# Eighteen early loads of a decoder layer, issued by turns on two queues instead of one

## The chip, the cores and the metric

The kernel runs on the 8 NeuronCores of one Trainium2 chip. Each core works by itself on its own 128 prompt positions and 4 sampled positions, with its own copy of all weights in its memory; the cores exchange nothing. The metric is the device time in microseconds (us) of the slowest core.

## What is computed

One decoder layer in float32 on 1024 prompt positions and 8 x 4 sampled ones, width 1024. Cut to what matters here:

```python
h = rmsnorm(x, g_mix_norm)
z = h @ w_in                     # columns: q (512) | k (128) | v (128) | B, C, h gates (3 x 512)
q, k = rope(rmsnorm(q, g_q), pos), rope(rmsnorm(k, g_k), pos)
o_attn = sliding_window_attention(q, k, v, sinks)          # window 128
o_conv = b_gate * conv3(c_gate * hc)
x = x + concat(rmsnorm(o_attn), rmsnorm(o_conv)) @ w_o
x = x + square(relu(rmsnorm(x) @ w_up)) @ w_down           # 4096 wide
x = x + sigmoid(rmsnorm(x, g_ple_norm) @ w_ple_gate) * (p @ w_ple)
```

## The kernel before

Everything is kept transposed: 128 features on the partitions, positions along the free axis. A core holds x as 8 tiles (k = 0 to 7) of 128 features x 260 positions (128 of the neighbour's halo, 128 own, 4 sampled). A matmul of the stream (line 515) takes a 128x128 block of weights and one such tile; in the profile each float32 matmul shows as two passes ("x2").

The program has one block for each engine, and each runs its own list in order; they meet only at semaphores. TensorE (PE) goes through a list of units, made at lines 68 to 94: first k and v together, for each x tile k (16 matmuls on the tile's own k/v weights), then q0 to q3, then c, h and b for j = 0 to 3, then the embedding, output, up, down and gate projections. A unit from q0 on needs one chunk of weights, 1024 columns on 128 partitions (8 blocks). Chunks are numbered in the order of their use: q0 to q3 are w0 to w3, c0 is w4, h0 is w5, b0 is w6 and so on.

**Loads.** All loads are issued by SyncE (SP), on its one DMA queue, in the order of their use. Line 335 loads `x_first` (x tile 0, its k/v weights and the gain vectors), line 337 the other seven rows `x_rest` (x tile k beside its k/v weights). The first ten chunks (`ALONE`) come one by one at line 348, each with a semaphore of its own (`alone_landed`); from there on two chunks come in one transfer (line 350), into a ring of 12 pair buffers; the wait on a free buffer (line 345) applies from the 13th pair on. Small tables are put between them (lines 338 to 341, issued at 352): `const` (the rotary tables) after w3, `attn` and `smp` after w7, and the embedding's weights later.

**Who waits for the early loads.** VectorE (DVE) scales each x tile as it lands (line 716, `h`) and adds up the squares (line 712, `x_sum`): 

```python
for k in range(KT):
    dve.wait_ge(x_landed[k], 16)
    dve.tensor_scalar(h[:, k, :], ...)          # L716
    if k > 1:
        add_squares(k - 1)                      # L712, waits for x_squared >= k
```

ScalarE (ACT) first loads its table and takes one square root of a constant (line 527), then squares each x tile as it lands (line 531, `x_sq`). PE warms up on ones (line 496), runs the k/v units as `x_landed` and `h` allow, and q0 waits for w0 (line 295). After q0's first two blocks PE sums the squares over the partitions (line 382, `norm0`), which needs all eight squares.

Of the kernel before, what the change touches and what calls it, by code (L numbers as in the profile page):

```python
# [24 lines left out]
KT = D // P  # L25
# [19 lines left out]
T = HALO + OWN + SMP  # L45
# [15 lines left out]
VEC_COLS = 48  # L61
KV_COLS = 2 * P
X_ROW = T + 2 * NM
# [53 lines left out]
ALONE = 10  # L117
# [18 lines left out]
def steps_at(table):  # L136
    at = {}
    for step, unit in table.items():
        at.setdefault(unit, []).append(step)
    return at  # L140


def layer(nc, ins, outs):
    ctx = ExitStack()
    with ctx:
# [3 lines left out]
        def place(name, shape):  # L149

            n = 4
            for s in shape[1:]:
                n *= s
            at = cursor[0]
            cursor[0] += (n + 31) // 32 * 32
            assert cursor[0] <= nc.sbuf_usable_end, (name, cursor[0] - nc.sbuf_usable_end)
            return nc.alloc_sbuf_tensor_at(name, shape, F32, offset=at)
# [8 lines left out]
        x_rows = place("x_rows", [P, VEC_COLS + KT * X_ROW])  # L166
# [76 lines left out]
        x_landed = [sem(f"x_landed{k}") for k in range(KT)]  # L243
# [4 lines left out]
        alone_landed = {c: sem(f"alone_landed{c}") for c in range(ALONE)}  # L248
# [36 lines left out]
        def chunk(c):  # L285
            return weights[:, (c // 2) % RING, c % 2, :]
# [12 lines left out]
        def wait_taken(eng, kind, n):  # L299

            if kind in "kv":
                eng.wait_ge(kv_taken[kind], 1)
            else:
                eng.wait_ge(bank_free[UNIT[kind, n] % BANKS], UNIT[kind, n] // BANKS + 1)
# [16 lines left out]
        def by_tile(a, cols):  # L321

            return a[:, cols].rearrange("p (m n) -> p m n", m=QT)

        block = ctx.enter_context(nc.Block())

        @block.sync
        def _(sp):


            def x_row(k):
                first, last = VEC_COLS + k * X_ROW if k else 0, VEC_COLS + k * X_ROW + T + KV_COLS
                return x_rows[:, first:last]

            sp.dma_start(x_row(0), ins["x_first"]).then_inc(x_landed[0], 16)  # L335
            for k in range(1, KT):
                sp.dma_start(x_row(k), ins["x_rest"][k - 1]).then_inc(x_landed[k], 16)  # L337
            small = {1: [(const_in[:, :], "const", const_landed)],
                     3: [(attn_in[:, :], "attn", attn_landed), (smp_in[:, :], "smp", attn_landed)],
                     5: [(w_p[:, 0:1024], "w_p", wp_landed[0])],  # L340
                     6: [(p[:, :], "p_t", p_landed), (w_p[:, 1024:2048], "w_p_rest", wp_landed[1])]}
            for pair in range(CHUNKS // 2):
                if pair >= RING:

                    sp.wait_ge(seg_done, CHUNK_DONE[2 * (pair - RING) + 1])
                if pair < ALONE // 2:
                    for c in (2 * pair, 2 * pair + 1):
                        sp.dma_start(chunk(c), ins["w_alone"][c]).then_inc(alone_landed[c], 16)  # L348
                else:
                    sp.dma_start(weights[:, pair % RING, :, :], ins["w"][pair - ALONE // 2]).then_inc(w_landed[pair % RING], 16)  # L350
                for dst, src, landed in small.get(pair, []):
                    sp.dma_start(dst, ins[src]).then_inc(landed, 16)

            sp.wait_ge(rope_done, 1)
            sp.dma_start(outs["k_t"], roped[:, MAIN]).then_inc(stored, 16)
            wait_taken(sp, "v", 0)
            sp.dma_start(outs["v_t"], v_z[:, MAIN]).then_inc(stored, 16)
            sp.wait_ge(u_made, 1 + 2 * CT)
            sp.dma_start(outs["u_t"], u[:, :, :]).then_inc(stored, 16)
            sp.dma_start(outs["k_old"], ins["k_old"]).then_inc(stored, 16)  # L360
            sp.dma_start(outs["v_old"], ins["v_old"]).then_inc(stored, 16)
            for n in range(KT):
                sp.wait_ge(y_made, n + 1)
                sp.dma_start(outs["y_t"][:, n, :], x2[:, n, :]).then_inc(stored, 16)
            sp.wait_ge(stored, 16 * (5 + KT))
# [156 lines left out]
        @block.scalar  # L522
        def _(act):
            at = steps_at(SIDE_AT)

            act.wait_ge(set_up, 3)
            act.activation(root[:, 0:1], eps[:, 0:1], ACT.Sqrt)
# [512 lines left out]
```

## Time and profile before

| | |
|---|---|
| time, median of 3 runs | 207.44 us (207.41 to 207.5) |
| the profiled execution: its own time | 207.17 us |
| its span on the slowest core (core 3) | 205.4 us (the eight cores: 204.3 to 205.4) |
| PE busy / PE weight loads busy | 199.8 us (97%) / 195.3 us (95%) |
| DVE / ACT / POOL busy | 78.4 / 34.4 / 29.0 us |
| moved by DMA | 55.41 MB in 11202 packets, all data on one queue (q1) |

The page cuts the span into 40 slices of 5.1 us. PE's share is 7, 9 and 8 tenths in the first three slices and 9 (90% or more) in all others but the last, where it is 3. The DMA engines moved 158, 259 and 276 GB/s in the first three slices and 319 to 357 from there until the weights are in. The span is the time from the first to the last instruction of a core; the run's own time has 1.77 us more around it.

### The profile page before, as it was taken

The page shows a single profiled execution, that of the slowest core. Times are in us where ns is not written, and L with a number is a line of the kernel's source. Part 1 is how long each engine was busy: PE and PEld are TensorE (multiplying, and loading weights), DVE is VectorE, ACT ScalarE, POOL GpSimd, SP SyncE. Part 2 cuts the span into 40 slices and gives each one's busy share as a digit, 9 for nine tenths or more (in the row PEclk, how much of TensorE's full clock was granted, in tenths as well). Part 3 has the DMA queues.
Part 4 walks back from the last instruction along what each step waited for, and adds up shares of the span by engine and source line. Part 5 has one row for each costly group of instructions (what it writes and reads, how often), then busy time and mean ns, then how long its engine had stood idle before and what let it go on. Part 6 is the DMA issues. An engine that isn't in the chain of part 4 may idle for free.

```text
span 205.4 us, 4097 instructions; the slowest of 8 cores (204.3 to 205.4 us)
## 1 busy us (share of the span) xinstructions
PE 199.8 (97%) x1697; PEld 195.3 (95%) x1697; DVE 78.4 (38%) x256; ACT 34.4 (17%) x94; POOL 29.0 (14%) x76
## 2 busy tenths in 40 slices
PE   7989999999999999999999999999999999999993
PEld 7868998999799999999999999999999999999993
DVE  1535774999465733322333332410110011011553
ACT  4311203983610410000000000000000000000421
POOL 3000152113434740000000000000110111011000
PEclk9999999999999999999999999999999999999999
DMA  6999999999999999999999999999999950000011
GB/s 158 259 276 344 326 336 340 320 357 333 337 332 327 341 340 345 325 351 327 354 340 346 341 337 332 332 349 324 319 345 337 337 211 3 0 0 3 13 54 40
DMA packets 11202, 55.41 MB, mean 270 GB/s; under 512 B 1280, under 2 KB 2832, under 8 KB 5680
## 3 DMA queue, kind: packets, MB, share of 16 engines
q1 hardware_dynamic: 11184, 55.15, 80.7%
q8 instruction: 13, 0.21, 0.4%
q14 instruction: 5, 0.04, 0.1%
HBM read 54.20 MB, written 1.08 MB: 269 GB/s over the span
## 4 chain that ended last, share of the span: by engine, by line
PE 89%; DMA 6%; SPq 2%; DVE 0%; issue 0%; ACT 0%
PE banks L515 85%; DMA weights<-in_w_alone 6%; SPq L337 1%; PE banks L415 1%; PE banks L442 1%; SPq L348 1%; PE banks L428 0%; PE banks L395 0%; PE banks L374 0%; PE banks L391 0%; PE banks L448 0%; SPq L335 0%; ACT sigm L618 0%; DVE sigm L915 0%; DVE t_scaled L906 0%
## 5 line engine op out<-in xcount | busy, mean ns | idle before, releaser
L515 PE MATMUL banks<-x1g,weights 128*128 128x132 f32 x512 | 58.0, 276 | 0.0
L515 PEld LDWEIGHTS banks<-x1g,weights 128*128 128x128 f32 x512 | 57.8, 190 | 0.0
L515 PE MATMUL banks<-sq,weights 128*128 128x132 f32 x512 | 57.8, 276 | 0.0
L515 PEld LDWEIGHTS banks<-sq,weights 128*128 128x128 f32 x512 | 57.7, 190 | 0.0
L515 PE MATMUL banks<-h,weights 128*128 128x132 f32 (+1 forms) x256 | 30.8, 279 | 1.2 <-DMA weights<-in_w_alone 1.2
L515 PEld LDWEIGHTS banks<-h,weights 128*128 128x128 f32 x256 | 29.8, 190 | 2.0 <-DMA weights<-in_w_alone 1.8
L896 DVE TENSOR_SCALAR relu<-banks 128x132 f32<-128x132 f32 x32 | 9.4, 295 | 37.7 <-PE banks L515 37.7
L612 ACT ACTIVATE x2g<-x,x_rows 128x132 f32<-128x132 f32 x8 | 3.2, 405 | 112.0 <-DVE x L902 112.0
L900 DVE TENSOR_TENSOR t_scaled<-banks,rvar 128x132 f32<-128x132 f32 x8 | 2.4, 295 | 51.4 <-PE banks L515 51.4
L515 PE MATMUL banks<-x2g,weights 128*128 128x132 f32 x128 | 14.7, 276 | 0.0
L515 PEld LDWEIGHTS banks<-x2g,weights 128*128 128x128 f32 x128 | 14.6, 190 | 0.0
L898 DVE TENSOR_TENSOR sq<-relu 128x132 f32<-128x132 f32 x32 | 9.4, 295 | 1.1
L691 POOL TENSOR_TENSOR norm_sum<-x 128x132 f32<-128x132 f32 x1 | 0.4, 405 | 63.0 <-DVE x L902 63.0
L694 POOL TENSOR_TENSOR norm_new<-x 128x132 f32<-128x132 f32 x7 | 2.8, 406 | 44.2 <-DVE x L902 44.2
L515 PE MATMUL banks<-h,x_rows 128*128 128x260 f32 x32 | 7.9, 410 | 0.0
L515 PEld LDWEIGHTS banks<-h,x_rows 128*128 128x128 f32 x32 | 6.5, 210 | 1.2 <-issue 0.2
L515 PE MATMUL banks<-mix_c,weights 128*128 128x132 f32 x64 | 7.5, 276 | 0.0
L515 PE MATMUL banks<-mix_a,weights 128*128 128x132 f32 x64 | 7.4, 276 | 0.0
L515 PEld LDWEIGHTS banks<-mix_c,weights 128*128 128x128 f32 x64 | 7.4, 190 | 0.0
L515 PEld LDWEIGHTS banks<-mix_a,weights 128*128 128x128 f32 x64 | 7.3, 190 | 0.0
L696 POOL TENSOR_TENSOR norm_sum<-norm_sum,norm_new 128x132 f32<-128x132 f32 x14 | 6.5, 463 | 1.1
L716 DVE TENSOR_SCALAR h<-x_rows 128x260 f32<-128x260 f32 x8 | 2.8, 355 | 7.7 <-DMA x_rows<-in_x_first 4.2
(160 smaller groups left out, 150.5 us busy)
## 6 DMA issues: line engine op xcount, KB each, us to landing
weights<-in_w SPq DMA_DIRECT2D x43, 1024.0 KB, 19.0
weights<-in_w_alone SPq DMA_DIRECT2D x10, 512.0 KB, 14.7
x_rows<-in_x_rest SPq DMA_DIRECT2D x7, 258.0 KB, 6.3
out_y_t<-x SPq DMA_DIRECT2D x8, 66.0 KB, 1.6
w_p<-in_w_p SPq DMA_DIRECT2D x1, 512.0 KB, 19.5
w_p<-in_w_p_rest SPq DMA_DIRECT2D x1, 512.0 KB, 18.4
x_rows<-in_x_first SPq DMA_DIRECT2D x1, 282.0 KB, 3.3
out_u_t<-u SPq DMA_DIRECT2D x1, 272.0 KB, 7.6
```

The source lines that it names most:

```text
L337: sp.dma_start(x_row(k), ins["x_rest"][k - 1]).then_inc(x_landed[k], 16)
L348: sp.dma_start(chunk(c), ins["w_alone"][c]).then_inc(alone_landed[c], 16)
L415: e = pe.matmul(banks[:, SCORE_BANKS[2 * i + g], e_ * 2 * WIN:(e_ + 1) * 2 * WIN], roped[rows, q0:q0 + OWN], roped[rows, 0:2 * WIN], start ...
L442: e = pe.matmul(banks[rows, B6, :], v_t[:, s, rows], p_t[:, g, s, :], start=(s == 0), stop=(s == 1))
L515: e = pe.matmul(bank, w, operand(kind, k), start=(i == 0 and first), stop=(last and part is None))
L612: act.activation(x2g[:, n, :], x2[:, n, :], ACT.Copy, scale=vec[:, V_PLE + n:V_PLE + n + 1])\
L694: pool.tensor_tensor(norm_new[:, n % 2, :], src[:, n, :], src[:, n, :], ALU.mult).then_inc(squared, 1)
L696: pool.tensor_tensor(norm_sum[:, :], norm_sum[:, :], norm_new[:, n % 2, :], ALU.add).then_inc(sums, 1)
L716: dve.tensor_scalar(h[:, k, :], x[:, k, :], vec[:, V_MIX + k:V_MIX + k + 1], None, ALU.mult).then_inc(h_made, 1)
L896: dve.tensor_scalar(relu[:, n % 2, :], out, 0.0, None, ALU.max).then_inc(free, 1)
L898: dve.tensor_tensor(sq[:, n, :], relu[:, n % 2, :], relu[:, n % 2, :], ALU.mult).then_inc(sq_made, 1)
L900: dve.tensor_tensor(t_scaled[:, n % 2, :], out, rvar1[:, :], ALU.mult).then_inc(free, 1)
```

## The change

Of the eighteen early loads half go to ACT's DMA queue: the x rows 1, 3, 5, 7 and the chunks w1, w3, w5, w7, w9. They stand at the head of ACT's block, ahead of its table load. SP keeps x rows 0, 2, 4, 6, the chunks w0, w2, w4, w6, w8, the small tables and all that follows. Semaphores, buffers and sizes stay as they are.

```diff
+        def x_row(k):
+            first, last = VEC_COLS + k * X_ROW if k else 0, VEC_COLS + k * X_ROW + T + KV_COLS
+            return x_rows[:, first:last]
...
         @block.sync
         def _(sp):
...
             sp.dma_start(x_row(0), ins["x_first"]).then_inc(x_landed[0], 16)
-            for k in range(1, KT):
+            for k in range(2, KT, 2):
                 sp.dma_start(x_row(k), ins["x_rest"][k - 1]).then_inc(x_landed[k], 16)
...
                 if pair < ALONE // 2:
-                    for c in (2 * pair, 2 * pair + 1):
-                        sp.dma_start(chunk(c), ins["w_alone"][c]).then_inc(alone_landed[c], 16)
+                    sp.dma_start(chunk(2 * pair), ins["w_alone"][2 * pair]).then_inc(alone_landed[2 * pair], 16)
...
         @block.scalar
         def _(act):
             at = steps_at(SIDE_AT)
+
+            for k in range(1, KT, 2):
+                act.dma_start(x_row(k), ins["x_rest"][k - 1]).then_inc(x_landed[k], 16)
+            for c in range(1, ALONE, 2):
+                act.dma_start(chunk(c), ins["w_alone"][c]).then_inc(alone_landed[c], 16)
 
             act.wait_ge(set_up, 3)
             act.activation(root[:, 0:1], eps[:, 0:1], ACT.Sqrt)
```

ACT's program from its start, before (x_rows<-in_x_rest is a load of an x row, weights<-in_w_alone that of a chunk, x_sq the squares):

```order
1 L527 ACT_TABLE_LOAD
2 L527 ACTIVATE root<-eps 128x1
3 L531 ACTIVATE x_sq<-x_rows 128x260 x8
4 L536 ACTIVATE root<-banks,eps 128x260
5 L539 ACTIVATE z_sq<-z 128x260
```

and of the change:

```order
1 L526 DMA x_rows<-in_x_rest 128x516 x4
2 L528 DMA weights<-in_w_alone 128x1024 x5
3 L531 ACT_TABLE_LOAD
4 L531 ACTIVATE root<-eps 128x1
5 L535 ACTIVATE x_sq<-x_rows 128x260 x8
6 L540 ACTIVATE root<-banks,eps 128x260
7 L543 ACTIVATE z_sq<-z 128x260
```

Nine DMA issues now stand ahead of the table load and of all eight squares; nothing behind them moved.

SP's program from its start, before:

```order
1 L335 DMA x_rows<-in_x_first 128x564
2 L337 DMA x_rows<-in_x_rest 128x516 x7
3 L348 DMA weights<-in_w_alone 128x1024 x4
4 L352 DMA const_in<-in_const 128x520
5 L348 DMA weights<-in_w_alone 128x1024 x4
6 L352 DMA attn_in<-in_attn 128x273
7 L352 DMA smp_in<-in_smp 16x134
8 L348 DMA weights<-in_w_alone 128x1024 x2
9 L350 DMA weights<-in_w 128x2048
```

and of the change:

```order
1 L335 DMA x_rows<-in_x_first 128x564
2 L337 DMA x_rows<-in_x_rest 128x516 x3
3 L347 DMA weights<-in_w_alone 128x1024 x2
4 L351 DMA const_in<-in_const 128x520
5 L347 DMA weights<-in_w_alone 128x1024 x2
6 L351 DMA attn_in<-in_attn 128x273
7 L351 DMA smp_in<-in_smp 16x134
8 L347 DMA weights<-in_w_alone 128x1024
9 L349 DMA weights<-in_w 128x2048
```

SP's list is the same without the nine loads that left it, so what follows them, the first pair of chunks among it, is nine issues nearer to the start.

## Rows read from the trace of the kernel before

**Rows 1.** Spans and granted TensorE clock of the cores.

```profile
core 0: 205.4 us, clock 1.000
...
core 3: 205.4 us, clock 0.999
```

**Rows 2.** Chain of waits, core 3: start, length, what (us).

```profile
6.03 12.86 DMA weights<-in_w_alone
```

**Rows 3.** DMA issues: count, KB of one, median us from issue to landing.

```profile
weights<-in_w_alone SPq DMA_DIRECT2D x10, 512.0 KB, 14.7
x_rows<-in_x_rest SPq DMA_DIRECT2D x7, 258.0 KB, 6.3
...
x_rows<-in_x_first SPq DMA_DIRECT2D x1, 282.0 KB, 3.3
...
const_in<-in_const SPq DMA_DIRECT2D x1, 260.0 KB, 13.6
```

**Rows 4.** Timeline of PE, core 3: start, length, engine, line, operation [idle before].

```profile
5.49 7.93 PE L515 MATMUL banks<-h,x_rows 128*128 128x260 f32 x32
14.23 0.72 PE L515 MATMUL banks<-h,weights 128*128 128x132 f32 x4 [0.81 <-DMA weights<-in_w_alone]
...
15.22 3.31 PE L515 MATMUL banks<-h,weights 128*128 128x132 f32 x28
18.94 2.07 PE L515 MATMUL banks<-h,weights 128*128 128x132 f32 x16 [0.40 <-DMA weights<-in_w_alone]
...
23.41 0.85 PE L515 MATMUL banks<-h,weights 128*128 128x134 f32 x6
```

**Rows 5.** Line L348 on core 3: w0 and w1, w2 and w3, w4 to w7.

```profile
L348 SPq DMA_DIRECT2D weights<-in_w_alone x2: 617/700/782, 4.5 to 5.2; - x2
DMA to landing us min/median/max: 9.6/9.9/10.2
...
L348 SPq DMA_DIRECT2D weights<-in_w_alone x2: 528/532/535, 6.0 to 6.6; - x2
DMA to landing us min/median/max: 12.9/13.2/13.5
...
L348 SPq DMA_DIRECT2D weights<-in_w_alone x4: 495/608/736, 7.9 to 9.8; - x4
DMA to landing us min/median/max: 14.2/15.7/17.2
```

**Rows 6.** Windows, core 3; the last three columns are PEclk, DMA share, GB/s.

```profile
5.00:6.00 1.00, 1.00 (x6) 0.90 (x5) 0.00 (x0) 0.00 (x0) 0.00 (x0) 1.00 0.75 114
11.00:13.00 2.00, 2.00 (x10) 1.62 (x9) 1.67 (x5) 0.76 (x2) 0.00 (x0) 1.00 0.91 201
16.00:24.00 8.00, 7.60 (x66) 7.32 (x65) 5.34 (x11) 0.90 (x2) 0.00 (x0) 1.00 0.99 341
```

**Rows 7.** Timeline of SP, core 3: the seven x rows after the first.

```profile
1.26 3.25 SPq L337 DMA_DIRECT2D x_rows<-in_x_rest  x7
```

**Rows 8.** PE's start on q0, and line L348 for w0 and w1, core 0.

```profile
14.98 0.61 PE L515 MATMUL banks<-h,weights 128*128 128x132 f32 x4
...
L348 SPq DMA_DIRECT2D weights<-in_w_alone x2: 643/677/711, 4.8 to 5.5; - x2
DMA to landing us min/median/max: 10.0/10.2/10.4
```

**Rows 9.** Timeline of ACT and DVE, core 3.

```profile
0.81 1.28 ACT L527 ACT_TABLE_LOAD   x1 [0.81 <-PEq L1019]
2.10 0.20 ACT L527 ACTIVATE root<-eps 128x1 f32<-128x1 f32 x1
4.15 0.74 ACT L531 ACTIVATE x_sq<-x_rows 128x260 f32<-128x260 f32 x2 [1.85 <-DMA x_rows<-in_x_first]
...
7.52 0.35 DVE L716 TENSOR_SCALAR h<-x_rows 128x260 f32<-128x260 f32 x1
7.79 0.42 DVE L712 TENSOR_TENSOR x_sum<-x_sum,x_sq 128x260 f32<-128x260 f32 x1
```

More of the change, by code:

```diff
@@ L328, in _ @@
         def _(sp):
-            def x_row(k):
-                first, last = VEC_COLS + k * X_ROW if k else 0, VEC_COLS + k * X_ROW + T + KV_COLS
-                return x_rows[:, first:last]
             sp.dma_start(x_row(0), ins["x_first"]).then_inc(x_landed[0], 16)
-            for k in range(1, KT):
+            for k in range(2, KT, 2):
                 sp.dma_start(x_row(k), ins["x_rest"][k - 1]).then_inc(x_landed[k], 16)
```

## The prediction

> **What bounds the kernel now.** First the cores: core 3 is the slowest at 205.4 us, and core 0 is as long [rows 1]. The profiled run took 207.17 us, 1.77 more than its span; the median of the three runs, 207.44, is 0.27 above it. Next the chain of waits on core 3: a load of a chunk, issued at 6.03, holds everything for 12.86 us, until 18.9 [rows 2]. Behind that the chain is PE almost alone. So what counts is when PE gets into its unbroken run, and the timeline of PE tells what keeps it: k and v run from 5.49 to 13.42, then PE stands 0.81 for w0 and starts q0 at 14.23; q1 ends at 18.53, PE stands 0.40 for w2 and starts q2 at 18.94; c0 begins at 23.41 without a wait [rows 4]. Every us by which these starts move goes into the time whole; nothing later gives it back, since PE does not wait for loads there.
>
> When do the chunks land? By line L348: w0 at 4.5 + 9.6 = 14.1, w1 at 5.2 + 10.2 = 15.4, w2 at 6.0 + 12.9 = 18.9, w3 at 6.6 + 13.5 = 20.1, w4 at 7.9 + 14.2 = 22.1, w7 at 9.8 + 17.2 = 27.0 [rows 5]. An issue takes SP 0.5 to 0.8 us, the wait to landing ten us and more: the transfers stand in line behind each other, not behind SP. From 16 to 24 us the DMA engines are busy 0.99 of the time at 341 GB/s [rows 6]. In one queue bytes arrive in the order of issue, and that order is the order of use.
>
> **The change, part by part.** *Half of the loads on a second queue.* No byte is saved. If the 16 DMA engines serve the two queues evenly, the two lists advance side by side, and a transfer lands when both lists have moved as much as it needs. By sizes [rows 3]: on SP w0 ends at 282 + 3 x 258 + 512 = 1568 KB of its list, on ACT w1 at 4 x 258 + 512 = 1544 KB. Together that is 3112 KB, which is exactly w1's place in the one queue (2088 KB of x, and 1024). So w0, which now has the first 512 KB behind x to itself, lands with w1: at 15.4 in place of 14.1. In the same way w2 lands with w3, at 20.1. For w4 SP's list is 1568 + 512 + 260 + 512 = 2852 KB, and ACT's is longer (3592 KB), so w4 lands at 5704 KB; in the one queue w4 is at 4908 and w7 at 6444 KB, so 796/1536 of the way between 22.1 and 27.0, which is 24.6.
>
> PE on core 3: q0 at 15.4 in place of 14.23, 1.2 later. From q0's start to q1's end are 4.3 us, so q2 is wanted at 19.7 and gets w2 at 20.1, against 18.94: still 1.2. c0 is wanted at 24.6 and w4 is there at 24.6. Then b0's chunk w6, at 3364 KB of SP's list and so at 6728, comes 284 KB behind w7's old place, at 27.9; c0 and h0 lie before it, two units of some 2.07 like q2's [rows 4], so b0 is wanted at 28.7 and this is hidden by 0.8. w5 (5136 KB) comes earlier than now. **+1.2 us.** On core 0 w1 lands at 5.5 + 10.4 = 15.9 against q0's start at 14.98: +0.9 [rows 8]. Core 3 stays the slowest.
>
> *Issue.* SP's seven x issues take 3.25, 0.47 each with the gap between them [rows 7], and x row 1 is now issued beside row 0, not behind it. If the engines have nothing to do at that moment, all that follows comes up to 0.47 earlier; if x row 0 already fills them, nothing is won. The trace has no second queue, so both ends stay; I take the middle, **-0.2 us**. Later issues run far ahead of the engines either way.
>
> *ACT's own work.* Its nine issues stand ahead of the table load: 4 x 0.47 and 5 x 0.65 (the mean of w0 to w3 [rows 5] and a gap of 0.04) is 5.1, so they end at 0.81 + 5.1 = 5.9. Table and root, 1.28 + 0.20, end at 7.4, the first two squares at 8.2 instead of 4.9 [rows 9]. Who waits: DVE adds these two squares ahead of scaling tile 3, so its `h` is there at 8.2 + 0.42 + 0.35 = 9.0. PE then has five tiles at 7.93/8 = 0.99 [rows 4], which end at 14.0; and as x rows 6 and 7 now land together, two tiles lie behind the last landing and not one, 13.4 + 0.99 = 14.4. Both are ahead of w0's 15.4: **nothing**, as long as that wait covers it. Without that cover (w0 as early as now) it is up to 0.2. The sums for `norm0` end 1 us behind the last x row and are covered alike.
>
> *PE's clock.* The granted clock is 1.00 in every window read and 0.999 over core 3, also across the gap of 0.81 [rows 1, 4, 6]. The gap ahead of q0 grows to some 2 us at most; I take nothing for it.
>
> The sum: 205.4 + 1.2 - 0.2 = 206.4, with 1.77 around it 208.2, and 0.27 up to the median of the runs: **208.4 us**. With the two ends of the issue term and 0.5 for scatter of landings (core 0's w1 is 0.5 behind core 3's) that is 207.9 to 209.2.
>
> **The rivals.** *1. The second queue fills holes: faster.* Between 5 and 6 us the engines moved 114 GB/s, from 11 to 13 201, against 341 later [rows 6]: 227 + 280 = 507 KB not moved, 1.5 us at 341. They had work queued then, so one queue alone does not keep them going. If two do, and the issue term comes whole, all is 1.9 earlier: w1 at 13.5, w3 at 18.2, w4 at 22.7. Then PE's own k/v work, which ends at 13.4, is next; q0 starts at 13.5, q2 at 18.2, c0 at 22.7: -0.7, 206.7 us. It turns to a gain when w1 lands ahead of 14.2, so when more than 1.2 us of holes go. Against it: the holes are as likely in memory or in the engines, which both queues share. The Trainium skill (DMA: Bandwidth & Descriptors, "Issuing engines are not separate DMA queues") says that loads issued by several engines run on the same 16 DMA engines and that only issue time is saved. By that rule this rival is out and the sum stands; the 0.99 busy share at 341 GB/s agrees with it, the holes are not explained by it.
>
> *2. The order is kept: no change.* An engine has 128/16 = 8 rows of a transfer. If it takes turns by whole shares of a transfer and not by rows, the old order comes out: x0, x1, ..., w0, w1, w2, w3; only behind const w5 comes ahead of w4. Then w4 is at 5420 KB, at 23.7 against 23.41: +0.3, less 0.2: 207.5 us. For it: nothing in this trace, which counts each row as a packet; against it only that. The Trainium skill (the same page, "Queues, rings and completion order") says that an engine changes from one queue to the next at packet bounds and drains a whole packet, typically 9 to 17 descriptors, first. With 8 rows and a completion mark per engine that would be this rival; no run here shows how large such a packet is.
>
> *3. ACT becomes the bound: far slower.* If two issuing engines hinder each other so that each issue takes twice as long, ACT ends its nine at 0.81 + 10.2 = 11.0, the first two squares at 13.2, tile 3's `h` at 14.0, k/v five tiles later at 18.9: q0 is 4.7 later, q2's wait of 0.40 goes, 207.44 + 4.3 = 211.7 us. It decides from the point where ACT's last issue ends behind 7.5. Against it: SP's issues alone run at a steady 0.5 to 0.8 [rows 5, 7].
>
> **The numbers.** Forecast (even turns, w0 with w1) 0.55, holes filled 0.22, order kept 0.17, ACT 0.06. A measurement here tells 0.2% from no change, 0.41 us: faster is below 207.03, slower above 207.85. Faster: the holes, and 0.03 of the kept order where the whole 0.47 comes: 0.25. Same: the rest of the kept order and 0.04 of the forecast's low edge: 0.18. Slower: 0.51 and ACT's 0.06: 0.57. The range 206.6 to 209.6 holds the forecast, the kept order and half of the filled holes, some 0.83. The forecast's own range is 207.9 to 209.2.
>
> **What would show it.** Right: w0 and w1 land within some tenths of each other, and w2 and w3 too; PE's wait ahead of q0 grows from 0.8 to some 1.5 us or more; ACT's table load starts near 6; the windows around 5 and 12 us still have their holes. Wrong: w0 a chunk's time (1.3 us) ahead of w1 (order kept), w1 before 14.2 (holes filled), k/v's end behind 15.4 with `x_sq` late (ACT), or a granted clock below 1.00 behind the longer gap.

## The result, and the profile after

The change takes 209.79 us (median of 4 runs, 209.33 to 210.16) against 207.47 (207.41 to 208.27) of the kernel before on the same chip: a ratio of 1.0097, 95% interval 1.0068 to 1.0127. It is slower by 2.3 us by the medians and by 2.0 by the ratio, where 1.0 was forecast. The median lies 0.19 above the range; the ratio, put on the 207.44 from which the forecast starts, gives 209.45, just inside it. On another chip, where the kernel before took 206.96 to 207.78, the change took 211.15 and 211.49 (e10 below): a ratio of 1.0193, interval 1.0158 to 1.0227. On some chips the cores of one die were in many executions granted a lower clock; all times and ratios here are of executions without that, except those of the first four runs below, where every core had 0.91 to 0.94.

Spans of three cores after, to be read against [rows 1]; the profiled execution took 210.16 us, 1.76 more than its longest span:

```profile
core 0: 208.4 us, clock 0.992
...
core 3: 208.0 us, clock 1.000
...
core 5: 208.4 us, clock 1.000
```

From the page of core 0 after: granted clock and GB/s by slices of 5.2 us, the two queues (SP's is q1, ACT's q10), and k/v's matmuls:

```profile
PEclk9799999999999999999999999999999999999999
...
GB/s 115 260 319 299 322 328 326 322 325 355 321 313 360 336 308 343 344 333 340 319 344 332 327 340 341 327 338 333 314 349 327 313 243 7 0 0 3 13 52 39
...
q1 hardware_dynamic: 9888, 51.48, 74.5%
q10 hardware_dynamic: 1296, 3.68, 6.0%
...
L514 PE MATMUL banks<-h,x_rows 128*128 128x260 f32 x32 | 8.9, 449 | 2.2 <-DVE h L720 2.2
```

The first slice moved 115 GB/s; in its first 5.2 us the same core moved 147 before. So on this core the second queue did not start the loads sooner, it started them later. (Cores 3, 5 and 6 moved 114 to 123 in that stretch, the other four 164 to 171; before, all eight moved 142 to 172.) The second slice has a granted clock of 7 tenths. The timeline of PE on core 0 after says where that hurts:

```profile
7.40 8.94 PE L514 MATMUL banks<-h,x_rows 128*128 128x260 f32 x32 [2.17 <-DVE h L720]
16.18 0.68 PE L514 MATMUL banks<-h,weights 128*128 128x132 f32 x4
...
26.35 2.86 PE L514 MATMUL banks<-h,weights 128*128 128x134 f32 x23 [1.54 <-DMA weights<-in_w_alone]
```

Before, k/v began near 5.5 [rows 4] and q0 on this core at 14.98 [rows 8]. Now k/v begin at 7.40, PE having stood 2.17 for x row 0's `h`; q0 begins at 16.18, 1.20 later than before; and c0 waits 1.54 for w4, where the c0 of [rows 4] had no wait. The chain of waits on core 0 after, in order of time, rests on that load, as it rested on w2 before [rows 2]:

```profile
5.21 21.00 DMA weights<-in_w_alone
...
26.35 3.89 PE banks L514 x32
```

On core 3 after, the same timeline shows the other half: k/v take 10.00 us instead of 7.93, and c0 comes late without a wait, at 26.05 in place of 23.41:

```profile
7.81 10.00 PE L514 MATMUL banks<-h,x_rows 128*128 128x260 f32 x32 [2.10 <-DVE h L720]
17.64 0.61 PE L514 MATMUL banks<-h,weights 128*128 128x132 f32 x4
...
26.05 3.13 PE L514 MATMUL banks<-h,weights 128*128 128x134 f32 x26
```

From c0's start to the end of the span it is 182 us on both cores, before and after (205.4 - 23.41, 208.0 - 26.05, 208.4 - 26.35). So c0's start carries the whole loss, and two things push it: **x row 0 comes late**, and **w4 comes late**.

*x row 0.* On cores 0, 3, 5 and 6 it lands 5.7 to 6.6 us after its issue, on the others 3.4 to 4.1 (core 0: 6.1, core 1: 3.5). In the window from 2 to 3 us (columns as in [rows 6]) core 0 and then core 1, its neighbour, moved:

```profile
2.00:3.00 1.00, 1.00 (x7) 1.00 (x6) 0.00 (x0) 0.00 (x0) 0.55 (x3) 1.00 0.62 36
...
2.00:3.00 1.00, 1.00 (x7) 1.00 (x6) 0.00 (x0) 0.00 (x0) 0.55 (x3) 1.00 0.90 235
```

The same holds for each pair of neighbours: 36 and 235, 232 and 84, 207 and 73, 41 and 233 GB/s. Before, all eight moved 174 to 257 in that window. One core of each pair starts late, and PE there has a gap of 2.17 (core 0), 2.10 (core 3), 2.25 (core 5) or 1.35 us (core 6) behind its warm-up.

*The clock at the gap.* Core 0 from 8 to 11 us, then k/v's matmul passes from 7 to 11.5 us on core 0 and on core 6 (min/median/max ns), and on core 3 the passes of the warm-up and those of k/v until 13.4 us:

```profile
8.00:11.00 3.00, 3.00 (x9) 2.33 (x8) 1.62 (x6) 2.13 (x7) 0.00 (x0) 0.50 1.01 294
```

```profile
L514 PE MATMUL banks<-h,x_rows x11: 383/641/641, 7.4 to 11.3; 128*128 128x260 f32 x11
```

```profile
L514 PE MATMUL banks<-h,x_rows x18: 382/382/458, 7.0 to 11.3; 128*128 128x260 f32 x18
```

```profile
L495 PE MATMUL banks<-ones x20: 421/421/582, 1.1 to 5.3; 128*128 128x128 f32 x20
...
L514 PE MATMUL banks<-h,x_rows x13: 507/641/770, 7.8 to 13.1; 128*128 128x260 f32 x13
```

On core 0 the clock falls behind the gap of 2.17: the granted clock is 0.50, the lower of its two levels (1.2 against 2.4 GHz), and a pass takes 641 ns instead of 382. On cores 3 and 5 it had not risen yet when the gap came. Their warm-up passes take 421 ns up to the last one (the last ones of core 0 take 275), and the first 13 and 14 passes of k/v 641 and 637 in the median, although their rows print a clock of 1.00 there. On core 6 the passes of k/v are fast from the first on. On five cores the kernel before starts k/v at the lower level too, but without a gap: on core 3 its first three passes take 641 ns, and on no core more than four are slow. So on cores 3 and 5 the gap costs its own length and 10 and 13 more slow passes than before.

*w4.* Core 3, the loads whose issue falls near 6 us: w5 (from ACT), w4 (from SP) and the landing of these two; then w7 (from ACT), and the landing of w4 and w7:

```profile
L528 ACTq DMA_DIRECT2D weights<-in_w_alone x1: 1097/1097/1097, 5.2 to 5.2; - x1
L347 SPq DMA_DIRECT2D weights<-in_w_alone x1: 809/809/809, 5.8 to 5.8; - x1
DMA to landing us min/median/max: 17.1/18.4/19.7
...
L528 ACTq DMA_DIRECT2D weights<-in_w_alone x1: 694/694/694, 6.3 to 6.3; - x1
DMA to landing us min/median/max: 19.4/19.5/19.7
```

w5 lands at 5.2 + 17.1 = 22.3, w4 at 5.8 + 19.7 = 25.5, w7 at 6.3 + 19.4 = 25.7. w4, which PE wants first, comes 3.2 behind w5 and beside w7; before, it landed at 22.1 [rows 5]. On all eight cores it lands about 2 to 4 us behind w5 and within about 1 us of w7. On core 3 the slow k/v and the late w4 meet within 0.6 us: w4 is there at 25.5, PE at 26.05.

### The profile page after: what moved, and what is told of

Same layout as the page of the kernel before. It is cut to its first block, busy times and chain, and to the rows that moved or that the text cites. A ratio compares the mean times of both kernels' runs of the same rounds, so it can differ in the third digit from the quotient of the medians.

```text
span 208.4 us, 4097 instructions; the slowest of 8 cores (206.1 to 208.4 us)
## 1 busy us (share of the span) xinstructions
PE 200.3 (96%) x1697; PEld 195.6 (94%) x1697; DVE 78.4 (38%) x256; ACT 33.9 (16%) x94; POOL 29.0 (14%) x76
## 4 chain that ended last, share of the span: by engine, by line
PE 86%; DMA 10%; SPq 2%; DVE 0%; issue 0%; ACT 0%
PE banks L514 82%; DMA weights<-in_w_alone 10%; SPq L337 1%; PE banks L414 1%; PE banks L441 1%; SPq L347 1%; PE banks L427 0%; PE banks L394 0%; SPq L351 0%; PE banks L373 0%; PE banks L447 0%; SPq L335 0%; ACT sigm L622 0%; DVE sigm L919 0%; DVE t_scaled L910 0%
## 5 line engine op out<-in xcount | busy, mean ns | idle before, releaser
L514 PE MATMUL banks<-h,x_rows 128*128 128x260 f32 x32 | 8.9, 449 | 2.2 <-DVE h L720 2.2
L514 PEld LDWEIGHTS banks<-h,x_rows 128*128 128x128 f32 x32 | 7.2, 226 | 3.7 <-DMA x_rows<-in_x_first 2.3
## 6 DMA issues: line engine op xcount, KB each, us to landing
weights<-in_w SPq DMA_DIRECT2D x43, 1024.0 KB, 19.3
```

The source lines that it names most:

```text
L514: e = pe.matmul(bank, w, operand(kind, k), start=(i == 0 and first), stop=(last and part is None))
```

## The experiments

After the result my theory was that both causes matter and that either alone keeps the slowest core about where it is, so that undoing one wins little. The rivals: one of the two carries nearly all; or a second queue costs something in whatever order its loads are put. Diffs are against the changed kernel.

### First runs: x by turns, warm-up, const

x by turns, all chunks on SP (e1):

```diff
-                    sp.dma_start(chunk(2 * pair), ins["w_alone"][2 * pair]).then_inc(alone_landed[2 * pair], 16)
+                    for c in (2 * pair, 2 * pair + 1):
+                        sp.dma_start(chunk(c), ins["w_alone"][c]).then_inc(alone_landed[c], 16)
...
-            for c in range(1, ALONE, 2):
-                act.dma_start(chunk(c), ins["w_alone"][c]).then_inc(alone_landed[c], 16)
```

> The x rows by turns on both queues as in the change; all ten chunks back on SP's queue. Theory 'order' (the loss is that chunks land in pairs and w4 behind w5): w0 lands a chunk's time ahead of w1 again, w4 ahead of w5, c0 does not wait; time 207.3 to 207.7. Theory 'start' (two queues at the start make x row 0 late on some cores; PE stands over 2 us behind its warm-up, and its clock falls to the lower level): on some cores x row 0 still lands behind 6.5 us, the k/v passes take 641 ns in place of 382 there, q0 starts at 16 to 18 on them, and the time stays at 209.0 to 209.8.

A longer warm-up on ones, which covers the wait for x row 0 (e4):

```diff
-WARM_UP = 10
+WARM_UP = 20
```

> The change with 20 warm-up matmuls in place of 10, so that PE works until about 7.4 us. Theory 'clock and order, each enough by itself': the k/v passes take 382 ns on all cores and q0 starts 1 to 2 us earlier on the late ones, but c0 still waits for w4 (24 to 26.5 us), so the time falls by 0.3 us at most: 209.4 to 209.8. Theory 'clock alone': it falls by 1 us or more, to 208.7 or less.

`const` goes from SP's queue to ACT's, behind w3, so that each queue has six transfers ahead of w4 and w4 is ahead of w5 (e5):

```diff
-            small = {1: [(const_in[:, :], "const", const_landed)],
-                     3: [(attn_in[:, :], "attn", attn_landed), (smp_in[:, :], "smp", attn_landed)],
+            small = {3: [(attn_in[:, :], "attn", attn_landed), (smp_in[:, :], "smp", attn_landed)],
...
+                if c == 3:
+                    act.dma_start(const_in[:, :], ins["const"]).then_inc(const_landed, 16)
```

> The change with the const table on ACT's queue between w3 and w5, so that w4 is 520 KB, 1.5 us, earlier and lands ahead of w5. Theory 'clock and order, each enough by itself': c0's wait goes on the early cores (their spans fall by 0.5 to 1.3 us), but the late cores are ready for c0 only at 26 us because of the low clock, so the time falls by 0.4 us at most: 209.3 to 209.8. Theory 'order alone': it falls by 1 us or more, to 208.7 or less.

The longer warm-up and the move of `const` together (e6):

> Both of these edits: 20 warm-up matmuls, and const on ACT's queue. Theory 'clock and order, each enough by itself': only now does the time fall, by 1.0 to 1.5 us, to 208.2 to 208.8; what is left over the kernel before is the late start of the stream, about 1 us on the late cores. If a third cause holds the time, it stays above 209.2.

Measured: 224.88 (e1), 224.41 (e4), 225.23 (e5) and 224.92 us (e6), the kernel before 223.13. At a granted clock of 0.91 to 0.94 PE is slower against the loads, and the change itself was not run there, so these four decide nothing about time; their kernels were run again.

### Who shares with whom: e2

x rows all on SP, ACT issues only the five odd chunks:

```diff
-            for k in range(2, KT, 2):
+            for k in range(1, KT):
                 sp.dma_start(x_row(k), ins["x_rest"][k - 1]).then_inc(x_landed[k], 16)
...
-            for k in range(1, KT, 2):
-                act.dma_start(x_row(k), ins["x_rest"][k - 1]).then_inc(x_landed[k], 16)
             for c in range(1, ALONE, 2):
```

> All x rows on SP, w1, w3, w5, w7, w9 at the head of ACT's block: this measures how two queues share the engines. Even turns: while both lists are open each gets half, by rows (2 KB against 4 KB, so the chunks up to two thirds); x row 7, at 2088 KB of SP's list, lands behind at least 4176 KB in all, so behind 17 us in place of 11.5, w9 lands at about 18 to 20, and the time rises by 5 us or more. Turns by whole transfers would look the same in bytes. If SP's queue went first, x row 7 would land at 12 and the time would not rise.

It took 215.79 us. Core 3 of it: ACT's fifth transfer (w9), SP's fifth (x row 4), and SP's eighth (x row 7):

```profile
L526 ACTq DMA_DIRECT2D weights<-in_w_alone x1: 503/503/503, 3.0 to 3.0; - x1
DMA to landing us min/median/max: 13.8/13.8/13.8
...
L337 SPq DMA_DIRECT2D x_rows<-in_x_rest x1: 439/439/439, 3.0 to 3.0; - x1
DMA to landing us min/median/max: 13.4/13.4/13.4
...
L337 SPq DMA_DIRECT2D x_rows<-in_x_rest x1: 583/583/583, 4.5 to 4.5; - x1
DMA to landing us min/median/max: 14.8/14.8/14.8
```

w9 lands at 16.8 and x row 4 at 16.4: fifth with fifth, although ACT's five are 5 x 512 = 2560 KB and SP's 282 + 4 x 258 = 1314. The two queues advance **by transfers (128 rows each), not by bytes**; a row of a chunk is as good a turn as a row of x. x row 7 came at 19.3. A queue with large rows takes more than its share from one with small rows. Whether a turn is one row or a transfer's share of eight these rows do not tell. The same order holds on the other seven cores (w9 0.2 to 1.1 us behind x row 4). Two of the expected signs came, x row 7 behind 17 us and a time more than 5 us longer; w9 came earlier than the expected 18 to 20.

### The first row alone: e3

ACT's table load and root ahead of its nine issues:

```diff
+            act.wait_ge(set_up, 3)
+            act.activation(root[:, 0:1], eps[:, 0:1], ACT.Sqrt)
+
             for k in range(1, KT, 2):
                 act.dma_start(x_row(k), ins["x_rest"][k - 1]).then_inc(x_landed[k], 16)
             for c in range(1, ALONE, 2):
                 act.dma_start(chunk(c), ins["w_alone"][c]).then_inc(alone_landed[c], 16)
-
-            act.wait_ge(set_up, 3)
-            act.activation(root[:, 0:1], eps[:, 0:1], ACT.Sqrt)
```

> The change with ACT's table load and first square root ahead of its nine issues, so that its first x row is issued 1.5 us behind SP's, and the rest of ACT's list stands where it was in time. Theory 'start' (two queues that begin together make x row 0 late): x row 0 lands by 5.5 us on all cores, PE's gap behind the warm-up stays under 1.5 us, all k/v passes take 382 ns; all cores then look like the early cores of the change, which spanned 206.1 to 206.5, so 207.9 to 208.5 us on a chip where the kernel before takes 207.5 (1.002 to 1.005 of it). Theory 'the second queue itself is slow': x row 0 lands on time but x row 1 or the squares are late and the loss stays, 209.3 or more (1.009).

It took 208.91, 210.44 and 210.5 us (the kernel before once, 207.84); two of the three lie above the 209.3 set for the rival theory. ACT's first issue came 0.31 behind SP's, at 1.12, and not the expected 1.5. That is enough for x row 0: it lands 2.9 to 3.6 us after its issue on all cores, as before [rows 3], and k/v begin at 5.1 to 5.5. But the slowest core now has another gap. Core 2, timeline of PE, then the window from 11 to 14 us:

```profile
11.24 7.18 PE L514 MATMUL banks<-h,x_rows 128*128 128x260 f32 x24 [3.19 <-DVE h L720]
18.27 0.61 PE L514 MATMUL banks<-h,weights 128*128 128x132 f32 x4
...
11.00:14.00 3.00, 2.75 (x9) 2.27 (x10) 2.60 (x9) 1.60 (x5) 0.00 (x0) 0.70 1.04 362
```

x row 2 came late there: it landed 9.5 us after its issue, 5.5 to 6.3 on the other seven cores. PE stood 3.19, again with a lower clock behind it. On core 4 c0 waited 1.98 for w4. The late first row is not all of it.

### The repeats

x by turns, all chunks on SP:

> The x rows by turns, all chunks on SP, a second time, since the first time the whole chip ran at a lower clock, the kernel before with it. Theory 'start': x row 0 is late (behind 6.5 us) on about half of the cores, and where PE's gap is then over 2 us the k/v passes take 641 ns; w0 lands a chunk's time ahead of w1, no wait for w4; q0 starts at 16 to 18 on the cores with the low clock, 208.5 to 209.8 us (1.005 to 1.011). Theory 'order alone': 207.3 to 207.8 (0.999 to 1.002).

208.19, 208.34 and 209.44 us. Two lie between the two forecasts, the third in that of 'start'. Chunks land in their old order, no c0 waits; what is left is the late first row. Core 2:

```profile
7.25 8.89 PE L515 MATMUL banks<-h,x_rows 128*128 128x260 f32 x32 [1.54 <-DVE h L719]
15.97 0.61 PE L515 MATMUL banks<-h,weights 128*128 128x132 f32 x4
```

Here too the clock had not risen when the gap came: the first seven passes of k/v take 641 ns and more, behind a gap of 1.54 only.

Longer warm-up and const:

> 20 warm-up matmuls and const on ACT's queue, a second time for the same reason. Theory 'clock and order, each enough by itself': all k/v passes at 382 ns, w4 lands ahead of w5, no wait at c0 over 0.3 us; what stays is w0 beside w1 and the late start: 208.2 to 208.8 us (1.003 to 1.007). If the low clock or w4 were not what held the change, it stays at 209.3 or more (1.009).

One run, 208.66 us, as the theory had it.

The next four ran on one chip, beside 7 runs of the kernel before (206.96 to 207.78). The change again:

> The change itself, beside the other runs of this group on one chip. Either theory: 209.3 to 210.2 us where the kernel before takes 207.4 to 207.9; the spans of the cores spread from 206 to 208.5, x row 0 behind 6.5 us on about half of them.

211.15 and 211.49 us, ratio 1.0193: more than expected. x row 0 was late on six of the eight cores (5.1 to 5.9 us after its issue), in two pairs on both. The slowest core is 5 (209.8 us), and it shows something that the first trace did not. Timeline of PE, then the window from 26 to 28 us:

```profile
26.03 5.56 PE L514 MATMUL banks<-h,weights 128*128 128x134 f32 x32 [2.11 <-DMA weights<-in_w_alone]
...
26.00:28.00 2.00, 1.97 (x9) 2.00 (x10) 0.69 (x2) 0.00 (x0) 0.00 (x0) 0.54 0.95 333
```

The wait for w4 is 2.11 us, the granted clock behind it 0.54, and the 32 passes of c0 and h0 take 5.56 us; on core 0 of the first trace, behind a wait of 1.54, they took 3.89. So the wait costs 2.11 + 1.67 = 3.8 us on this core.

const ahead of w5, w4 in its old place:

> The change with const on ACT's queue between w3 and w5, a second time (lower clock on the whole chip the first time). Theory 'clock and order, each enough by itself': w4 lands ahead of w5 and cores with x row 0 on time fall by about 1 us, to 205.0 to 205.6; cores on which the clock falls stay at 207.5 to 208.4, so the time falls little, 209.0 to 209.8. 'Order alone': 208.5 or less.

208.5 us (median of 10, 208.24 to 209.91), ratio 1.0069, interval 1.0042 to 1.0095: of the 1.93% that the change lost on this chip in its two runs, 1.24 are back, and the two intervals are far apart. Against the 1.0097 of the first chip (1.0068 to 1.0127) the intervals overlap. c0 follows without a wait on all cores. What remains is a k/v that began late, at 7.10 on core 0 and at 7.92 on core 3, which is the slowest (207.1 us): its clock had risen by the end of the warm-up and fell to 0.50 behind the gap. Core 0, then core 3:

```profile
16.35 0.72 PE L513 MATMUL banks<-h,weights 128*128 128x132 f32 x4 [0.66 <-DMA weights<-in_w_alone]
...
24.86 3.82 PE L513 MATMUL banks<-h,weights 128*128 128x134 f32 x32
...
7.92 8.94 PE L513 MATMUL banks<-h,x_rows 128*128 128x260 f32 x32 [2.71 <-DVE h L721]
```

The longer warm-up alone:

> The change with 20 warm-up matmuls, a second time. Theory 'clock and order, each enough by itself': all k/v passes at 382 ns, but c0 still waits for w4 at 24 to 26.5 us, so the late cores stay at 207 to 208.2 and the time falls by 0.4 us at most, 209.2 to 209.8. 'Clock alone': 208.7 or less.

209.99 and 210.06 us; no interval. That is 1.3 less than the two runs of e10, where 0.4 at most was expected; two runs against two leave open whether it is the warm-up. All passes of k/v take 382 to 457 ns on the core shown and none is slow on the others, but c0 waits for w4 as before: core 6, which is the slowest,

```profile
7.52 7.69 PE L514 MATMUL banks<-h,x_rows 128*128 128x260 f32 x32
...
26.23 2.98 PE L514 MATMUL banks<-h,weights 128*128 128x134 f32 x24 [1.86 <-DMA weights<-in_w_alone]
```

e3 and e1 together (table and root first, x by turns, all chunks on SP):

> Both causes undone, the second queue kept: ACT's table load and root first, then its four x rows; all chunks on SP in their order. Theory 'start and order are all of it': x row 0 by 5.2 us on all cores, w0 a chunk's time ahead of w1, w4 ahead of w5, no low clock: spans as before, 204.3 to 205.4, time 207.3 to 208.0 (0.998 to 1.002). If a second queue costs something by itself, the spans stay 0.5 us or more above those of before on most cores, 208.2 or more.

208.54 us is the middle of its 7 runs (207.88 to 210.37); ratio 1.0075, interval 1.0033 to 1.0117. Neither a late first row nor a late w4 is left: x row 0 lands 3.0 to 3.7 us after its issue, no c0 waits. Core 0, the slowest at 206.8 us: ACT at its start, then PE at the end of k/v.

```profile
0.81 1.28 ACT L527 ACT_TABLE_LOAD   x1 [0.81 <-PEq L1022]
1.12 1.39 ACTq L530 DMA_DIRECT2D x_rows<-in_x_rest  x3
...
15.36 1.11 PE L515 MATMUL banks<-h,x_rows 128*128 128x260 f32 x4 [1.85 <-DVE h L719]
16.31 0.61 PE L515 MATMUL banks<-h,weights 128*128 128x132 f32 x4
```

x row 7, the last on ACT's queue, is issued at 2.5 and lands 12.3 later, at 14.8; before, on this core, at 4.1 + 9.4 = 13.5. On all eight cores it comes later than before, at 12.9 to 14.8 in place of 11.5 to 13.5. ACT's queue starts 0.31 behind SP's, so its last row now has the first chunk of SP's queue beside it (w0, at 15.6 on this core). That reading is argued, not tried.

### The sum of them

The slowest of eight cores is a matter of tails, so here is the typical one too: the median span of all cores with a granted clock above 0.985, over all runs of a kernel.

| kernel | typical core (cores) | us |
|---|---|---|
| before, chip of e10, e5b, e4b, e9 | 204.8 (124) | 206.96 to 207.78 |
| the change (e10) | 206.8 (38) | 211.15, 211.49 |
| warm-up (e4b) | 206.8 (36) | 209.99, 210.06 |
| const (e5b) | 205.8 (80) | 208.24 to 209.91 |
| table first, x alone by turns (e9) | 205.3 (82) | 207.88 to 210.37 |
| before, chip of e1b, e3, e6b | 204.7 (44) | 207.84 |
| table first (e3) | 206.4 (36) | 208.91 to 210.5 |
| const and warm-up (e6b) | 206.0 (32) | 208.66 |
| x alone by turns (e1b) | 205.2 (30) | 208.19 to 209.44 |

A typical core loses 2.0 us to the change on this chip; over its first four runs, on the first chip, the typical span is 207.3. w4's place is half of the 2.0 (206.8 to 205.8 with const moved), and x rows by turns alone cost 0.5. What the late first row costs a typical core is not settled: between e3 and the change it looks like 0.3 (1.7 lost on one chip, 2.0 on the other), but x rows by turns cost 0.5 with it (e1b) and without it (e9). The longer warm-up wins nothing that shows there. My theory fell in its main point: undoing the order of w4 and w5 alone, which it expected to win little (209.0 to 209.8), gave 208.5. Of the rivals the first holds for about half of the typical core's loss, and for more of the time if the two runs of e10 are taken as they are; the second, that a second queue costs something in any order, for the rest, as no version with two queues reached the kernel before.

## Why the prediction was right or wrong

**The direction and its mechanism.** Even turns of two queues were forecast, and they came: on core 3 w0 lands at 3.6 + 11.9 = 15.5 (15.4 less 0.2 was said), and w1 at 15.9:

```profile
L347 SPq DMA_DIRECT2D weights<-in_w_alone x1: 562/562/562, 3.6 to 3.6; - x1
L528 ACTq DMA_DIRECT2D weights<-in_w_alone x1: 617/617/617, 3.8 to 3.8; - x1
DMA to landing us min/median/max: 11.9/12.0/12.1
```

On the cores that started early it holds less well: on core 1 w0 at 14.4, w1 at 16.1, nearer to rival 2. The step from there to the time did not come as forecast. PE's wait ahead of q0 was to grow from 0.8 to some 1.5 us; it is gone on cores 0, 3 and 5, which decide the time, because k/v themselves ended with w0 or behind it, and it is 1.06 at most on the others. The loss came at k/v and at c0.

**The term that was mis-sized: w4.** The prediction shared the engines by KB: w4 at 24.6 us, just when c0 wants it. They share by transfers, and that differs where `const` (260 KB) on SP stands beside w5 (512 KB) on ACT. w4 is the eighth transfer of SP's list, so it lands with ACT's eighth, w7: at 2852 + 3080 = 5932 KB, which is 1024/1536 of the way from 22.1 to 27.0, 25.4 us. Measured on core 3: 25.5. With this term put right and the issue term at nothing, c0 starts 2.1 later than 23.41 and the sum is 205.4 + 2.1 + 1.77 + 0.27 = 209.5 us, against 209.79. That it comes so close is in part luck: on core 3 c0 did not wait for w4, as the slow k/v held it longer still, until 26.05; on core 0 w4 came only at 26.2, as the late start of that core's loads comes on top of the count; and on the four cores that started early it landed at 23.9 to 24.3. e5b shows that w4's place matters: w4 back in seventh place, c0 without a wait, 208.5.

**The issue term had the wrong sign.** It was to be -0.47 to 0. Two queues started at the same moment (both at 0.81) brought x row 0 not earlier but, on one core of each pair, 2.0 to 3.3 us later, and k/v began at 7.05 to 7.95 there in place of some 5.5. The bound "below nothing" was left out without a reason.

**The clock.** "I take nothing for it" was for the gap ahead of q0. The gaps that mattered were others, ahead of k/v (2.10 to 2.25 us) and ahead of c0 (2.11): the clock fell to its lower level behind them, or had not yet risen when they came. So one step that failed is the search for gaps at one place only. The other is the reading that the clock is 1.00 from the start, because the rows print it: core 3's warm-up and its first three k/v passes before ran at the lower level, as their lengths show (421 and 641 ns).

**ACT.** Forecast: issues until 5.9, tile 3's `h` at 9.0, covered by the wait for w0. Core 3's timeline of ACT, and its squares in the groups of lines:

```profile
0.81 2.97 ACTq L526 DMA_DIRECT2D x_rows<-in_x_rest  x4
3.81 3.92 ACTq L528 DMA_DIRECT2D weights<-in_w_alone  x5
7.76 1.28 ACT L531 ACT_TABLE_LOAD   x1 [7.76 <-issue]
...
L535 ACT ACTIVATE x_sq<-x_rows 128x260 f32<-128x260 f32 x8 | 2.9, 410 | 1.4 <-DMA x_rows<-in_x_rest 1.4
```

Issues took longer in the mean (0.74 and 0.78 each, where 0.47 and 0.65 were counted) and ended behind 7.5, the point set for rival 3. It still did not decide on core 3: the squares waited 1.4 for x rows, so the rows were later than ACT. On core 1, whose x row 0 came on time, the chain came as forecast: DVE waited 1.37 for the squares and began tile 3's `h` at 9.01, PE stood 0.79 ahead of that tile, and a wait of 0.38 for w0 covered it. On core 3 the term was covered too, but by the late rows and the slow passes and not by w0.

**The rivals.** Rival 1 (holes filled) is out as a gain, but its holes did not stay where they were, as the prediction's sign for being right had it. From 11 to 13 us core 3 moved 311 GB/s in place of 201 [rows 6]; from 5 to 6 us it moved 85 in place of 114, and core 0 154 in place of 85. In sum nothing was won: over the first 24 us cores 0 and 3 moved 257 and 258 GB/s, where it was 270 and 271 before, and no core came above 274, where the best one had 276. The Trainium skill (DMA: Bandwidth & Descriptors, "Issuing engines are not separate DMA queues") says that a second issuing engine saves issue time only. The first trace of the change agrees in that no core moved more over the first 24 us than the best one before; but the order of arrival changed as well, and with it the time. Rival 2 (order kept) is out for w4, which lands beside w7 and not at its 23.7 on core 3, and in part open for w0 and w1.

## What to carry to other kernels

Before a load list goes on two queues, write the two lists side by side by number of transfers of equal rows: here the n-th of one landed with the n-th of the other, though their sizes differed by a factor of two, so a small table on one side sets back all that is behind it. Keep the load that is wanted first alone at the head, and look for the wait that is added at every consumer, not just at the first. A new gap of PE may cost slow passes behind it as well as its own length, so price both, and read the clock from the length of the passes too, not from the granted clock alone.

## What the runs showed of the hardware

- With both queues started at 0.81, one core of each pair of neighbours moved, in the first trace of the change, 36 to 84 GB/s from 2 to 3 us, its neighbour 207 to 235. With ACT's first issue at 1.12 instead all moved 174 to 290 in e9, and in e3 seven moved 199 to 247 and one 90; x row 0 was on time on all cores of both. The pair stays uneven even so: over the first 5.2 us one core of each pair moved 103 to 131 GB/s and its neighbour 145 to 182, in each of the eight traces of the change, e10, e1b, e3, e4b, e5b, e6b and e9; before, all were between 142 and 172. Core 0 and core 1 of e9 (the last number is GB/s):

```profile
0.00:5.20 5.20, 4.14 (x19) 4.14 (x20) 0.36 (x1) 1.91 (x3) 1.88 (x13) 1.00 0.63 115
...
0.00:5.20 5.20, 4.14 (x19) 4.14 (x20) 0.36 (x1) 1.91 (x3) 1.88 (x13) 1.00 0.62 163
```

The Trainium skill (HBM Reference, "Specifications (TRN2)") says that the two cores of a pair share one memory's bandwidth. It fits that the late one is one of a pair, but from 2 to 3 us a pair's sum is lower when one is late (36 + 235 = 271) than before (174 + 214 = 388), so a lack of bandwidth does not explain it. What does stays open.

- Two queues share the engines by transfers of 128 rows: 2560 KB of chunks went by beside 1314 KB of x rows (e2).
- Where PE's clock had risen, it fell to its lower level behind gaps of 2.11 (e10), 2.17 (the change), 2.71 (e5b) and 3.19 us (e3), and did not behind 1.54 (the change), 1.86 (e4b) and 1.98 (e3). Where it had not risen by the end of the warm-up, k/v began with 7 or more slow passes behind gaps of 1.15 (e5b), 1.54 (e1b), 2.10 and 2.25 us (the change), and with none behind 1.35 (the change): there the length of the gap alone does not tell.
- ACT issues DMAs while its table load runs: the load lasts from 0.81 to 2.09, the first issue behind it in the program starts at 1.12 (e9).
